# A two-layer streaming encoder on 8 cores: layer 1's sigmoid written to SBUF with an in-place scan, and a token-major gate

### What does this kernel compute?

```python
# layer 0: differential attention            # layer 1: stick-breaking attention
h = rms_norm(x, norm_g)
q, k, v, gate = split(h @ w_in)               # D_MODEL 1024, 8 heads of 2*64 | 16 heads of 64
# layer 0: q, k RMS-normed per 64; s = q.k/8 - slope*dist, chunk-causal mask
a = softmax(s)[0] - lam * softmax(s)[1];  o = rms_norm(a @ v) * 0.8
# layer 1
z = q.k / 8;  before = k_pos < q_pos
log_keep = where(before, log_sigmoid(z) - z, 0)
a = where(before, exp(log_sigmoid(z) + reverse_cumsum(log_keep) - log_keep), 0);  o = a @ v
# both
y = (o * silu(gate)) @ w_out;  return x + y, k, v
```

### What does the change do?

In layer 1 the sigmoid is written from PSUM into the run's row of `Pb` in SBUF, and the scan reads and writes that row in place. `Pb` has four rows where it had three, `ab` two where it had three. z of run n waits for the sigmoid of n-2, no longer for its scan. In the host order z and sigmoid stand one run further ahead: the scan at tick t is that of t-1, the difference of t-3, transposes and copy of t-4, the product of t-5.

The gate is projected token-major, as 128 more columns of the projection with k and v (512 columns in layer 0, 384 in layer 1). tanh reads it from the staging tile `stg`, GpSimd makes silu of it in two passes into `gt`, and the product with the output moves ahead of the output's transpose (`osc` in layer 0, `oe` in layer 1, now on VectorE); the eviction after the transpose is a copy on ScalarE (`oTev`). To make room, the cached keys have one load tile where they had two, and `th` and `lamv` lie in `sqs`. At a change of layer ScalarE and GpSimd get waits.

```diff
@@ Builder.attn1, the host order
+            if self.hbase + 4 <= t and t - 4 < n:
+                a.append(("aT", dict(hc=hcs[t - 4])))
+            if self.hbase + 1 <= t and t - 1 < n:
+                a.append(("car", dict(hc=hcs[t - 1])))
             if self.hbase + 3 <= t and t - 3 < n:
-                a.append(("aT", dict(hc=hcs[t - 3])))
-            if t < n:
-                a.append(("car", dict(hc=hcs[t])))
-            if self.hbase + 2 <= t and t - 2 < n:
-                a.append(("dif", dict(hc=hcs[t - 2])))
-            if self.hbase + 3 <= t and t - 3 < n:
-                a.append(("aev", dict(hc=hcs[t - 3])))
+                a.append(("dif", dict(hc=hcs[t - 3])))
+            if self.hbase + 4 <= t and t - 4 < n:
+                a.append(("aev", dict(hc=hcs[t - 4])))
             if t < n:
                 a += [("z", dict(hc=hcs[t])), ("sg", dict(hc=hcs[t]))]
...
-            if t < n:
-                b.append(("scan", dict(hc=hcs[t])))
+            if self.hbase + 1 <= t and t - 1 < n:
+                b.append(("scan", dict(hc=hcs[t - 1])))
@@ z on TensorE
-                q.wait_ge(v_scan, n - 1)
+                q.wait_ge(a_sg, n - 1)
@@ sigmoid on ScalarE
                     q.wait_ge(p_z, n + 1)
-                    e.activation(out=z, in_=z, func=AF.Sigmoid, scale=-1.0).then_inc(a_sg, 1)
+                    q.wait_ge(g_d, n - 3)
+                    e.activation(out=Pb[:nq, n % 4, 0:w], in_=z, func=AF.Sigmoid, scale=-1.0).then_inc(a_sg, 1)
@@ scan on VectorE
-            q.wait_ge(g_d, n - 2)
             q.wait_ge(g_car, n + 1)
             q.wait_ge(a_sg, n + 1)
-            e.tensor_tensor_scan(out=P[:, 0:w][:, ::-1], data0=z[:, ::-1],
+            e.tensor_tensor_scan(out=P[:, 0:w][:, ::-1], data0=P[:, 0:w][:, ::-1],
@@ difference on GpSimd
-                    q.wait_ge(p_at, n - 2)
+                    q.wait_ge(p_at, n - 1)
@@ the gate's product, once per block of 512 tokens, on GpSimd
+            elif name == "gm":
+                f0 = 384 if v["layer"] == 0 else 256
+                g32 = stg[s_][:p_, :nt_, f0:f0 + 128]
+                q.wait_ge(a_th, it["n"] + 1)
+                e.tensor_tensor(out=th[:p_, :nt_, :], in0=th[:p_, :nt_, :], in1=g32, op=ALU.mult).then_inc(g_g1, 1)
+                q.wait_ge(g_g1, it["n"] + 1)
+                kt = bk["t0"] // 128
+                e.tensor_tensor(out=gt[v["st"]][:p_, kt:kt + nt_, :], in0=th[:p_, :nt_, :], in1=g32,
+                                op=ALU.add).then_inc(g_gm, 1)
@@ osc in layer 0, on VectorE
-                e.tensor_tensor(out=on16[i2][:nq, :nm, :], in0=od[i2][:nq, :nm, :],
-                                in1=om[i2][:nq, :nm, :].to_broadcast([nq, nm, 128]), op=ALU.mult).then_inc(v_on, 1)
+                for m in range(nm):
+                    ins = e.scalar_tensor_tensor(out=on16[i2][:nq, m, :], in0=od[i2][:nq, m, :],
+                                                 scalar=om[i2][:nq, m, :], in1=gt[u["st"]][:nq, blk["q0"] // 128 + m, :],
+                                                 op0=ALU.mult, op1=ALU.mult)
+                ins.then_inc(v_on, 1)
```

More of the change, by code:

```diff
@@ L29 @@
 C_TRI = C_BDS + 8 * 16
-C_TRI16 = C_TRI + 128
-NC16 = C_TRI16 + 16
+NC16 = C_TRI + 128
 F_BT = 0
@@ L78, in wait_ge @@
             self.eng.wait_ge(sem, val)
-FILLS = ("qkv", "kv", "q1", "gate", "qkT", "k1T", "ckT", "op", "hT", "oT")
-ACT_EMPTIES = ("qkvev", "kvev", "q1ev", "k1Tev", "qkTev", "ckev", "hev")
-DVE_EMPTIES = ("gst", "og", "opadd")
+FILLS = ("qkvg", "kvg", "q1", "qkT", "k1T", "ckT", "op", "hT", "oT")
+ACT_EMPTIES = ("qkvgev", "kvgev", "q1ev", "k1Tev", "qkTev", "ckev", "hev", "oTev")
+DVE_EMPTIES = ("opadd",)
 class Plan:
@@ L112, in emit @@
             self.cnt["mu"] += 1
-        if name in FILLS and it.get("part", 1) == (0 if name == "kv" else 1):
+        if name in FILLS and it.get("part", 1) == 1:
             it["F"]["pm"] = self.cnt["pm"]
@@ L240, in __init__ @@
         self.sq = None
+        self.nred = 0
         self.kc = []
@@ L271, in in_proj @@
                     piece.append(dict(cost=860 * bk["nt"] // 512, stages=st))
[L272 to L281, removed]
             out.append((bk["bi"], piece))
@@ L296, in tile_pieces @@
         bk["kst"] = dict(v=v, bk=bk, u=tag)
-        need = [old["vcast"], old["vst"], old["kst"]] + ([old["kcast"]] if "kcast" in old else []) if old else []
-        name = "qkv" if v["layer"] == 0 else "kv"
+        need = [old["vcast"], old["vst"], old["kst"], old["gm"]] + ([old["kcast"]] if "kcast" in old else []) if old else []
+        name = "qkvg" if v["layer"] == 0 else "kvg"
+        prior = [self.gth] if self.gth else []
+        gth = dict(v=v, bk=bk, u=tag, need=prior)
+        bk["gth"] = gth
+        bk["gm"] = self.gth = dict(v=v, bk=bk, u=tag)
+        v["gm"] = bk["gm"]
         for i in range(bk["ntile"]):
             f = dict()
-            parts = 2 if v["layer"] == 0 else 1
-            for part in range(parts):
+            if v["layer"] == 0:
+                v["lastmm"] = f
+            for part in range(2):
                 hev = [self.hev[v["si"], v["layer"], bk["t0"] // 128 + i]]
                 st = [(0, name, dict(v=v, bk=bk, i=i, F=f, part=part, u=tag, need=hev, hev=hev))]
-                if part == parts - 1:
+                if part == 1:
                     ev = dict(v=v, bk=bk, i=i, F=f, u=tag, need=need, old=old)
@@ L321, in tile_pieces @@
                                    (2.2, "vst", bk["vst"]), (2.2, "kst", bk["kst"])]
-                pieces.append(dict(cost=650 if v["layer"] == 0 else 870, stages=st))
+                pieces.append(dict(cost=865 if v["layer"] == 0 else 650, stages=st))
         v["vc"] = bk["vcast"]
@@ L602, in build @@
                     self.kc.append(f)
-                    loads.append(dict(unit=u, c4=c4, k=k, old=self.kc[k - 2] if k >= 2 else None))
+                    loads.append(dict(unit=u, c4=c4, k=k, old=self.kc[k - 1] if k >= 1 else None))
                     u["ckev"] = dict(unit=u, c4=c4, F=f)
-                    fill.append(dict(cost=230, gate=[loads[c4]], after=p.now + (14.0 if c4 < 2 else 24.0),
+                    fill.append(dict(cost=230, gate=[loads[c4]], after=p.now + 14.0 + 8.0 * c4,
                                      stages=[(0, "ckT", dict(unit=u, c4=c4, k=k, F=f)), (1.0, "ckev", u["ckev"])]))
-                for c4 in range(2):
-                    p.later(5.0, "kcload", loads[c4])
-                    fill[c4]["stages"].append((0.5, "kcload", loads[c4 + 2]))
+                p.later(5.0, "kcload", loads[0])
+                for c4 in range(3):
+                    fill[c4]["stages"].append((0.5, "kcload", loads[c4 + 1]))
             og = {}
@@ L702, in build_program @@
         V1 = [sb("V1%d" % i, [128, 17, 129], BF16) for i in range(2)]
-        gT = [sb("gT%d" % i, [128, NT], BF16) for i in range(2)]
+        gt = [sb("gt%d" % i, [128, 17, 128], BF16) for i in range(2)]
         wi = [sb("wi%d" % i, [128, 8, 512], BF16) for i in range(2)]
@@ L707, in build_program @@
         h16 = [sb("h16%d" % i, [128, D], BF16) for i in range(2)]
-        stg = [sb("stg%d" % i, [128, 4, 384], F32) for i in range(2)]
+        stg = [sb("stg%d" % i, [128, 4, 512], F32) for i in range(2)]
         qk16 = [sb("qk16%d" % i, [128, 4, 256], BF16) for i in range(2)]
         sqs = sb("sqs", [128, 4, 256], F32)
-        th = sb("th", [128, 512], F32)
+        sflat = sqs[:].rearrange("p a b -> p (a b)")
+        th = sflat[:, 0:512].rearrange("p (i d) -> p i d", i=4)
+        lamv = sflat[:, 512:768].rearrange("p (a b) -> p a b", a=4)
         gtile = sb("gtile", [128, D], F32)
@@ L723, in build_program @@
         om = [sb("om%d" % i, [128, 2, 1], F32) for i in range(2)]
-        kc = [sb("kc%d" % i, [128, 4, 128], BF16) for i in range(2)]
+        kc = sb("kc", [128, 4, 128], BF16)
         kTs = sb("kTs", [128, PAST], BF16)
         Vs = sb("Vs", [128, 16, 129], BF16)
-        Pb = sb("Pb", [128, 3, 1025], F32)
-        ab = [sb("ab%d" % i, [128, 1024], BF16) for i in range(3)]
+        Pb = sb("Pb", [128, 4, 1025], F32)
+        ab = [sb("ab%d" % i, [128, 1024], BF16) for i in range(2)]
         aTs = [sb("aTs%d" % i, [128, 8, 128], BF16) for i in range(2)]
@@ L749, in build_program @@
         d_wi = [sem("d_wi%d" % i) for i in range(2)]
-        d_kc = [sem("d_kc%d" % i) for i in range(2)]
+        d_kc = sem("d_kc")
         v_lam, a_lam, g_one = sem("v_lam"), sem("a_lam"), sem("g_one")
@@ L791, in prog_pe @@
                     pe_attn1(e, q, name, it)
-                elif name in ("qkv", "kv", "q1", "gate", "op"):
+                elif name in ("qkvg", "kvg", "q1", "op"):
                     pe_project(e, q, name, it)
@@ L804, in pe_unit @@
                 else:
-                    q.wait_ge(v_scan, u["start"]["scan"])
+                    q.wait_ge(a_sg, u["start"]["sg"])
                     q.wait_ge(a_at, u["start"]["aev"])
-                    q.wait_ge(a_oe, u["start"]["oe"])
```

(53 more changed lines are left out.)

103 lines of the change are left out of this document (40 added, 63 removed).

### Where does the old version spend its time?

The page is one execution under the profiler, slowest core; times in us unless marked ns, Lnnn a source line. Parts: engine busy times, 40 slices in busy tenths (PEclk is TensorE's granted clock), DMA queues, the critical chain, the costliest instruction groups (busy, mean ns, idle before and its releaser), DMA issues.

```text
span 4584.8 us, 90192 instructions; the slowest of 8 cores (4557.1 to 4584.8 us)
## 1 busy us (share of the span) xinstructions
PE 3367.9 (73%) x30024; PEld 1999.1 (44%) x30024; DVE 2333.4 (51%) x2757; ACT 2469.7 (54%) x4291; POOL 2045.9 (45%) x2727
## 2 busy tenths in 40 slices
PE   4677777777777777765777777778777777777777
PEld 2444444444444444433444444444444444444433
DVE  2344443336666666654534444433465565556556
ACT  4555555445556666654345555555455556555544
POOL 3333333215555655554333443331365565555544
PEclk8888888888778888876978888879777777777878
DMA  4311111332111110121432222233310120220122
GB/s 119 58 29 31 31 31 33 86 102 47 24 24 24 29 22 22 24 72 61 146 52 42 39 39 42 38 63 114 75 29 19 29 33 15 33 31 17 25 65 94
DMA packets 265392, 218.90 MB, mean 48 GB/s; under 512 B 74912, under 2 KB 239648, under 8 KB 264944
## 3 DMA queue, kind: packets, MB, share of 16 engines
q1 hardware_dynamic: 160688, 154.41, 10.9%
q0 software_dynamic: 104256, 58.73, 10.0%
HBM read 170.77 MB, written 101.06 MB: 59 GB/s over the span
## 4 chain that ended last, share of the span: by engine, by line
PE 43%; DVE 17%; issue 14%; ACT 11%; POOL 11%; DMA 2%; DVEq 1%; ACTq 0%; POOLq 0%; SPq 0%
PE ps L840 6%; DVE sb_Pb L1242 6%; PE ps L975 5%; PE ps L844 5%; PE ps L820 5%; ACT ps L1023 5%; PE ps L833 5%; POOL sb_ab L1293 5%; PE ps L907 4%; PE ps L963 4%; ACT sb_aTs L1031 3%; POOL sb_rq L1347 3%; PE ps L934 2%; DVE sb_Pb L1215 2%; PE ps L986 2%
## 5 line engine op out<-in xcount | busy, mean ns | idle before, releaser
L1242 DVE TENSOR_TENSOR_SCAN sb_Pb<-ps,sb_Pb,sb_cf 128x1024 f32<-128x1024 f32 (+9 forms) x816 | 1389.5, 1717 | 957.0 <-ACT ps L1023 925.2
L1293 POOL TENSOR_TENSOR sb_ab<-sb_Pb 128x1024 bf16<-128x1024 f32 (+9 forms) x816 | 1139.6, 1397 | 767.4 <-DVE sb_Pb L1242 678.2
L1031 ACT ACTIVATE sb_aTs<-ps 128x1024 bf16<-128x1024 bf16 (+8 forms) x816 | 607.6, 745 | 897.2 <-PE ps L975 894.9
L1016 ACT ACTIVATE sb_Pb<-ps,sb_cf 128x512 bf16<-128x512 f32 (+1 forms) x1024 | 637.7, 662 | 219.2 <-PE ps L907 216.9
L1023 ACT ACTIVATE ps<-ps 128x1024 f32<-128x1024 f32 (+9 forms) x816 | 624.7, 766 | 87.4 <-PE ps L967 43.6
L975 PE MATMUL ps<-sb_c,sb_ab 128*128 128x128 bf16 (+1 forms) x4624 | 459.0, 243 | 163.2 <-POOL sb_ab L1293 119.3
L844 PE MATMUL ps<-sb_hT,sb_wi 128*128 128x512 bf16 (+1 forms) x1728 | 460.7, 396 | 100.0 <-ACT sb_qT L1073 57.5
L840 PE MATMUL ps<-sb_wi,sb_hT 128*128 128x384 bf16 (+1 forms) x2112 | 502.2, 371 | 40.4 <-DVE sb_gT L1198 27.1
L907 PE MATMUL ps<-sb_V,sb_Pb 128*128 128x129 bf16 x4368 | 438.2, 242 | 76.9 <-DVE sb_Pb L1215 76.9
L963 PE MATMUL ps<-sb_kT,sb_qT 64*128 64x512 bf16 (+4 forms) x1296 | 440.1, 408 | 40.7 <-DVE sb_Pb L1242 36.5
L833 PE MATMUL ps<-sb_wi,sb_hT 128*128 128x256 bf16 (+1 forms) x2112 | 353.1, 324 | 152.1 <-DVE sb_gT L1198 121.2
(11 more groups left out here) (86 smaller groups left out, 3588.5 us busy)
## 6 DMA issues: line engine op xcount, KB each, us to landing
sb_xt<-xp SPq DMA_DIRECT2D x64, 512.0 KB, 4.4
sb_wi<-win POOLq DMA_DIRECT2D x32, 1024.0 KB, 9.8
v0p<-sb_stg SPq DMA_DIRECT2D x64, 256.0 KB, 2.3
k0p<-sb_stg SPq DMA_DIRECT2D x64, 256.0 KB, 2.3
x1p<-sb_xt SPq DMA_DIRECT2D x32, 512.0 KB, 3.2
v1p<-sb_stg SPq DMA_DIRECT2D x64, 256.0 KB, 2.3
k1p<-sb_stg SPq DMA_DIRECT2D x64, 256.0 KB, 2.8
sb_xt<-x1p SPq DMA_DIRECT2D x32, 512.0 KB, 3.3
```

What stands on the lines that cost most here:

```text
L1016: e.activation(out=dst, in_=src, func=AF.Exp, bias=cf[:pk, st["bcol"]:st["bcol"] + 1]).then_inc(a_exp, 1)
L1031: e.activation(out=aTs[n % 2][:pk, 0:nt, 0:nq], in_=src[:pk, 0:nt, 0:nq], func=AF.Copy).then_inc(a_at, 1)
L1242: e.tensor_tensor_scan(out=P[:, 0:w][:, ::-1], data0=z[:, ::-1], data1=cf[:nq, F_Z:F_Z + 1].to_broadcast([nq, w]), initial=P[:, w:w + 1], ...
L1293: e.tensor_tensor(out=ab[n % 3][:nq, 0:w], in0=Pb[:nq, n % 3, 1:w + 1], in1=Pb[:nq, n % 3, 0:w], op=ALU.subtract).then_inc(g_d, 1)
```

### How fast was the old version?

| | us |
|---|---|
| median of 3 timed runs (4583.6 to 4678.65) | 4660.09 |
| time of the profiled execution | 4586.67 |
| its span, slowest core (all cores 4557.1 to 4584.8) | 4584.8 |
| TensorE busy | 3367.9 (73%) |
| VectorE busy | 2333.4 (51%) |
| ScalarE busy | 2469.7 (54%) |
| GpSimd busy | 2045.9 (45%) |

### Did it help?

The kernel now needs 9.7% more time.

The changed kernel takes 5037.6 us in the median (5008.99 to 5061.55), the kernel before 4612.99 us in the same comparison: a ratio of 1.0972, 95% interval 1.0938 to 1.1006, so 9.7% slower.

A forecast was written before the change was run, and what follows sets the result against it. No engine is full, so TensorE's work plus the gaps left by the hand-over chain set the time. 4585 - 200 (scan wait) - 50 (gate) + 25 (GpSimd products) = 4360 us, range 4200 to 4560.

The forecast's parts named there:

- The wait before the scan should shrink clearly.: Layer 1, scan waiting for ScalarE: one run more in flight saves 0.25 us in each of 816 runs, about 200 us.
- the scan at 2.35 us and the difference at 1.93 us: Layer 1, 1024 keys: VectorE scan and GpSimd difference times, part of 7.2 us spread over four runs, 1.8 us each.
- its way to the other side: Layer 1: scan reading SBUF stretches 20 to 30%, DVE (VectorE) paces, about 4700 us; chance of slower 0.07.
- The row that it cited: Elementwise SBUF pass, 760 ns in layer 0, 1058 ns beside GpSimd in layer 1: the model for a stretched scan.
- The gate ... 210 to 260 us of TensorE work: Projections, both layers: gate moved into the wider projection saves this over 128 blocks; 50 us counted in the time.
- GpSimd gets two products ... 250 us in all.: Gate on GpSimd: two 512-column products per block, about 1 us each; 25 us counted against the change.
- a net gain of 25 us: Gate change: 50 us counted for less TensorE work, against 25 us for the added GpSimd products.
- the sum: Whole kernel: 4585 - 200 (run further ahead) - 50 (gate on TensorE) + 25 (GpSimd products) = 4360 us.

### Why was the prediction wrong?

The prediction was 4360 us, with a 7% chance of slower; measured were 5028.8 us against 4582.2, 9.7% more. The main cause is that the scan, once it reads the sigmoids from SBUF, has both its streamed inputs there, the sigmoids and the zeros, and in that form VectorE and a GpSimd instruction that reads SBUF take turns instead of running side by side. That one edit on the kernel before, without the gate and without the longer order, took 4952.5 us, 8.1% more than before. A second fault lies in the host order: with the scan reading PSUM again, the longer order and the gate still took 5004.5 us. The two overlap:

| layer 1, run further ahead, token-major gate | gating of the output ahead of the scan | scan ahead of it |
|---|---|---|
| scan reads SBUF | 5028.8 us (the change) | 4971.8 us |
| scan reads PSUM | 5004.5 us | 4478.4 us |

Medians, from three comparisons, in each of which the kernel before took 4582 to 4590 us. Undoing either fault alone gives back 24 us (the scan's input; not clear of the noise) or 57 us (the order), undoing both 550 us (5028.8 - 4478.4). So neither share can be quoted by itself; with the order mended the scan in SBUF costs 493 us, with the scan in PSUM the order costs 526 us. The lower left field carries one thing that the change does not have, the next scores waiting on TensorE for a scan (433 us), so it overstates what the order does in the changed kernel. That the order alone, with the scan short and in place in SBUF, costs as much was not measured.

Point by point:

- **"The wait before the scan should shrink clearly."** It did: the scan's wait for ScalarE went from 925 us to 35 us. The gain that was hung on it, 0.25 us for each of 816 runs, did not come, because the time went into the scans themselves and into a new wait on VectorE.
- **The step that failed: the scan at 2.35 us and the difference at 1.93 us were carried over unchanged into the new form.** In layer 1 the 1024-column ones took 3.16 and 2.63 us in the changed kernel. Over 816 runs the scans grew by 582 us and the differences by 372 us; a copy of one column on GpSimd went from 184 ns (median before) to 1111 ns in the mean, because it stood until the scan beside it was over. The prediction named this as its way to the other side, at 20 to 30% longer scans and 4700 us, and gave it 7%; it had the mechanism in part, on VectorE and not on GpSimd, and too small. The scan grew by 43%. The row that it cited, a VectorE pass with two SBUF inputs at 760 ns in layer 0 and 1058 ns beside a busy GpSimd, was the sign, and the scan before had escaped it only because one of its inputs lay in PSUM. A test of this compares two copies of the changed kernel with one PSUM bank less for the projections, the one with the scan's zeros in PSUM, the other with them in SBUF: a 1024-column scan took 2334 ns instead of 3049, the difference 1892 instead of 2570, the copy 186 instead of 1297, and the kernel 5233.1 us instead of 5480.9. The same test with both banks, or on the kernel before, was not made, so the price of the zeros alone is known only there.
- The Trainium skill, page "SBUF — State Buffer", section "SBUF: two separate sides", says the same of the port pair that VectorE and GpSimd share: it is "an exclusive lock, not a bandwidth split", taken by whichever instruction starts first for its whole length, on VectorE's side also by one with two SBUF inputs, and then only against a GpSimd instruction that reads SBUF. The trace agrees: a one-column copy that began during a scan ended with it (0.03 us apart, by GpSimd's rough records), a 128-column scan took 1650 ns instead of 479, and the GpSimd memset, which reads nothing, stayed at 96 ns.
- **What the prediction did not see: the instruction that takes the product out of PSUM moved from ScalarE to VectorE.** Before, ScalarE copied it and VectorE gated it after the transpose; now the gating itself reads the product. It waits for the product on TensorE, and VectorE keeps its order. With the run further ahead, the scan behind it had its input ready and could have gone first; in the order of before it could not, since the scores and the sigmoid of the same run had to come first. VectorE stood 529 us in front of it, 897 us when the scan read PSUM, 299 us with the old order. Moving the scan ahead of it took the kernel from 5004.5 to 4478.4 us with the scan in PSUM, but only from 5028.8 to 4971.8 us with the scan in SBUF, though the wait fell from 529 to 146 us. An instruction moved to another engine brings its wait along.
- **"The gate ... 210 to 260 us of TensorE work" less.** Mis-sized. With the gate change alone the projections took 1146.6 + 164.6 = 1311.2 us where they took 502.2 + 460.7 + 353.1 = 1316.0 us before. The number of columns is the same in both forms, 8 matmuls fewer per block with wider ones in their place, and the time followed the columns. The estimate worked with whole-kernel means of groups that stand in different layers; that this is where it went wrong is argued, not shown.
- **"GpSimd gets two products ... 250 us in all."** They took 170 + 183 = 353 us with the gate alone and 431 us in the changed kernel. With the gate change alone the kernel was 0.8% slower (4622.4 us), where the forecast counted a net gain of 25 us for it. Its first scan starts at 1084 us where it started at 1035 us before, and the stretch between its two layers 1 is some 20 us longer, while those themselves are 29 us shorter. So the loss is in layer 0, and the changed kernel has it too (48 and some 20 us); which of its edits there costs it was not tried.
- **The clock.** TensorE was busy 178 us more for 1152 matmuls fewer. Its granted clock in layer 1, in stretches of 200 us, was 0.65 to 0.77 of full speed in most of them where the kernel before had 0.70 to 0.85, nearer to the lower level (1.2 GHz) of its two than before; TensorE had by then more and longer gaps, 459 us of them before the transposes that wait for the difference, where it had been 119 us. That the slower chain brought the clock down, and not the clock the chain, fits the runs: with both faults undone the mean clock was back at 0.825 to 0.835 (0.816 to 0.823 before), and with the gate change alone, at 0.819 to 0.824, the same 28872 matmuls were busy 3354.1 us. How much of the time the clock took was not measured apart.
- **The longer order was a sound idea.** With the scan in PSUM and ahead of the gating, it took 4478.4 us; the kernel with the old order, the scan in PSUM and the same gate took 4622.4 us. That is 144 us where the sum had 200 us, once both faults were out of its way. The scan ahead of the gating was not tried in the old order, so the 144 us are of the two together.

### What carries over to other kernels?

Before an operand moves from PSUM to SBUF, count the streamed SBUF inputs that the VectorE instruction will then have: at two, it and the GpSimd instructions here that read SBUF ran one after the other. So cost both engines' times from before as a sum, here 1389.5 us of scans and 1139.6 us of differences: 2529 us, by itself as long as the 2532 us that layer 1 took with the two side by side. A constant broadcast operand counts as one of the two. Moving it to PSUM undid the exclusion, but as tried it took a bank from the projections, which cost 452 us and gave 248 us back. And when a step changes engine or the pipeline gets deeper, write down the order of each engine again and look at what now waits at the head of a queue in front of work that is ready.

### What did the runs show of the hardware?

- A VectorE scan with sigmoids and zeros both in SBUF, and GpSimd copies or differences from SBUF, held each other up for the length of an instruction or more: a GpSimd copy of one column took up to 2.21 us (0.18 us at least), a scan up to 5.80 us, where with one input in PSUM no scan took over 2.35 us. (Some copies still took up to 1.18 us there; what held those was not looked into.) It made no difference which of the two inputs lay in PSUM.
- Reading and writing the same SBUF row in place cost the scan nothing: 2334 ns for 1024 columns with the zeros in PSUM, 2346 ns from PSUM to SBUF.
- The 512-token projections took the same TensorE time for the same number of columns, 1311 against 1316 us, with 1152 matmuls fewer.
